# Half of the fourth projection group in step with the first modulation, and the query sums three tiles later

**Profiler page.** How to read it: one execution, slowest core, us unless ns; L and a number is a source line. 1 busy time by engine, 2 the same in 40 slices (tenths; PEclk the granted TensorE clock), 3 DMA queues, 4 the chain that set the end, 5 groups by cost and what they waited for, 6 DMA issues and landing times.

```text
span 2176.7 us, 38390 instructions
## 1 busy us (share of the span) xinstructions
PE 2135.8 (98%) x15214; PEld 1930.7 (89%) x15214; DVE 1131.8 (52%) x2088; ACT 961.2 (44%) x1047; POOL 1662.6 (76%) x676
## 2 busy tenths in 40 slices
PE   7999999999999999999989999999999999999999
PEld 4799999987789988888989999998788998888899
DVE  2149793856555544545563885675666445431010
ACT  3344444473334544444354444437533354444442
POOL 2578688767765999998868886877767579998876
PEclk8999999999999999999999999999999999999999
DMA  9976445445443798898955664554545358966654
GB/s 392 416 273 221 157 158 182 155 145 179 164 150 117 253 365 326 300 349 302 387 189 196 200 210 141 173 164 149 165 160 171 126 187 313 349 202 200 233 181 154
DMA packets 123586, 481.96 MB, mean 221 GB/s; under 512 B 13588, under 2 KB 17972, under 8 KB 110772
## 3 DMA queue, kind: packets, MB, share of 16 engines
q1 hardware_dynamic: 123284, 479.85, 63.0%
q10 hardware_dynamic: 160, 0.13, 0.0%
HBM read 473.49 MB, written 6.31 MB: 220 GB/s over the span
## 4 chain that ended last, share of the span: by engine, by line
PE 40%; POOL 31%; issue 22%; DVE 4%; ACT 1%; DVEq 1%; POOLq 0%; ACTq 0%
POOL wl L559 31%; PE ps L961 13%; PE ps L962 12%; PE ps L963 12%; DVE score L1689 1%; ACT wh L580 0%; DVE cacc L1748 0%; PE ps L1369 0%; POOLq L558 0%; PE ps L1376 0%; DVE top L1696 0%; PE ps L1357 0%; PE ps L1303 0%; DVEq L1695 0%; DVE probs L1711 0%
## 5 line engine op out<-in xcount | busy, mean ns | idle before, releaser
L559 POOL TENSOR_TENSOR wl<-raw,wh 128x1024 fp32r<-128x1024 f32 x672 | 1662.4, 2487 | 501.1 <-ACT wh L580 499.8
L580 ACT CAST wh<-raw 128x1024 fp32r<-128x1024 f32 x672 | 705.6, 1053 | 1109.2 <-PE ps L963 837.2
L961 PE MATMUL ps<-ah,wh 128*128 128x256 f32 x3008 | 864.1, 287 | 8.8 <-issue 5.3
L962 PE MATMUL ps<-al,wh 128*128 128x256 f32 x3008 | 852.7, 283 | 0.0
L963 PE MATMUL ps<-ah,wl 128*128 128x256 f32 x3008 | 852.6, 283 | 0.0
L961 PEld LDWEIGHTS ps<-ah,wh 128*128 128x128 f32 x3008 | 578.8, 192 | 18.5 <-issue 16.6
L962 PEld LDWEIGHTS ps<-al,wh 128*128 128x128 f32 x3008 | 578.9, 192 | 3.6 <-issue 3.4
L963 PEld LDWEIGHTS ps<-ah,wl 128*128 128x128 f32 x3008 | 578.7, 192 | 0.0
L961 PE MATMUL ps<-wh,ah 128*128 128x512 f32 (+1 forms) x832 | 319.7, 384 | 0.9 <-POOL wl L559 0.9
L963 PE MATMUL ps<-wh,al 128*128 128x512 f32 (+1 forms) x832 | 317.1, 381 | 0.0
L962 PE MATMUL ps<-wl,ah 128*128 128x512 f32 (+1 forms) x832 | 317.1, 381 | 0.0
(11 more groups left out here) (284 smaller groups left out, 1600.0 us busy)
## 6 DMA issues: line engine op xcount, KB each, us to landing
raw<-w_piece SPq DMA_DIRECT2D x672, 512.0 KB, 3.4
modw<-w_ada SPq DMA_DIRECT2D x64, 1024.0 KB, 7.6
adaw<-w_first SPq DMA_DIRECT2D x32, 1024.0 KB, 13.1
gbias<-b_gate SPq DMA_DIRECT2D x24, 256.0 KB, 4.5
xs<-xt SPq DMA_DIRECT2D x2, 2048.0 KB, 10.3
skew<-stage SPq DMA_DIRECT2D x8, 256.0 KB, 4.8
bias<-skew SPq DMA_DIRECT2D x2, 1024.0 KB, 8.5
gcb<-grow SPq DMA_DIRECT2D x8, 256.0 KB, 3.8
```

The lines of the kernel that those rows point to most:

```text
L559: nc.gpsimd.tensor_tensor(wl[:, s], raw[:, s], wh[:, s].bitcast(F32), ALU.subtract).then_inc(sem("w_split"), 1)
L580: A.copy(wh[:, s], raw[:, s]).then_inc(sem("w_rounded"), 1)
L961: M.matmul(o, lh, rh, start=start, stop=False, skip_group_check=True)
L962: M.matmul(o, lh, rr, start=False, stop=False, skip_group_check=True)
```

**Starting point.**

| | before |
|---|---|
| median of 3 runs (lowest, highest) | 2177.35 us (2177.11, 2178.42) |
| the profiled execution: its time, its span | 2178.45 us, 2176.7 us |
| granted TensorE clock, mean of full speed | 0.996 |
| busy: TensorE, weight loads, GpSimd | 98%, 89%, 76% of the span |
| busy: VectorE, ScalarE | 52%, 44% |
| DMA, mean | 221 GB/s, 481.96 MB |
| chain that ended last | TensorE 40%, GpSimd 31%, issue 22%, VectorE 4% |

**Task.**

```python
for layer in range(DEPTH):
    shift, scale, gate = jnp.split((cond @ w_ada[layer] + b_ada[layer])[:, None, :], 3, axis=-1)
    h = rms_norm(x, norm_g[layer]) * (1.0 + scale) + shift
    (qkv_a, z_a, beta_raw, alpha_raw, glu_in, z_b, q_c, k_c, v_c, z_c,
     q_i, k_i, w_i, gate_raw) = split_columns(h @ w_in[layer])
    ...
    a_half, b_half = jnp.split(glu_in, 2, axis=-1)
    u = causal_depthwise_conv(a_half * jax.nn.sigmoid(b_half), conv_b_w[layer]) + conv_b_b[layer]
    ...
    q_c = rms_norm(q_c.reshape(bsz, seq, ATT_HEADS, ATT_HEAD_DIM), q_norm_g[layer])
    k_c = rms_norm(k_c.reshape(bsz, seq, ATT_KV_HEADS, ATT_HEAD_DIM), k_norm_g[layer])
    o_c = dsa_sparse_attention(q_c, k_c, v_c, q_i.reshape(bsz, seq, IDX_HEADS, IDX_HEAD_DIM), k_i, w_i, rel_bias)
```

**Change tried.** Half of the columns of glu group 3 (two of four column tiles, in bank 6) is computed in step with the first three quarters, one piece a quarter; that piece holds four tiles of 128 rows by 256 columns, for which the host lays group 3 out anew. The half's last piece and the other half (bank 7) follow behind the fourth quarter. The modulation's turned rows and the scale move from bank 6 to bank 7, and the products of `h` use bank 7 alone. The first load of the parameters is cut to the 64 columns that the modulation needs, the rest loads behind the modulation. ScalarE loads the table of the tanh early. In both layers the query sums, their turn and the index scores stand ahead of tiles 4, 6 and 8 of the first `qkv` group instead of 1, 3 and 5.

```diff
         UNIT_W = (UNIT_A, 7, 11, KT - 1, KT)
-        PIECES_BEHIND = {7: (0, 1), 8: (2,), 9: (3,), 10: (4,), 11: (5,)}
+        PIECES_BEHIND = {7: (0, 1), 8: (2,), 9: (3,), 10: (4,), 11: (5,), 12: (6,)}
         NORM = (2, 0, 1, 3)
...
                 if n == 5:
-                    sp.dma_start(par[:], params).then_inc(sem("par_landed"), 16)
+                    sp.dma_start(par[:, 0, 0:4 * KT], params[:, 0, 0:4 * KT]).then_inc(sem("par_landed"), 16)
...
-                    chunks = [(g, j) for q in range(4) for g in range(3) for j in range(2 * q, 2 * q + 2)]
+                    chunks = [piece for q in range(3) for piece in (
+                        (0, 2 * q), (0, 2 * q + 1), (1, 2 * q), (1, 2 * q + 1), (3, q), (2, 2 * q), (2, 2 * q + 1))]
+                    chunks += [(g, j) for g in range(3) for j in (6, 7)]
+                    chunks += [(3, j) for j in range(3, 8)]
...
                                 if n >= at:
-                                    chunk(6 * ((n - at) // 8) + i)
-                    for i in range(20, 24):
+                                    chunk(7 * ((n - at) // 8) + i)
+                    chunk(23)
+                    sp.dma_start(par[:, 0, 4 * KT:], params[:, 0, 4 * KT:]).then_inc(sem("par_landed"), 16)
+                    sp.dma_start(par[:, 1], params[:, 1]).then_inc(sem("par_landed"), 16)
+                    for i in range(24, 32):
                         chunk(i)
                     masks_load()
                     sp.wait_ge(sem("bias_row"), 2)
                     for h in range(HEADS):
                         sp.dma_start(skew[h], stage[h // 6][:, h % 6, :]).then_inc(sem("skew_stored"), 16)
-                    hc += 24
-                    group("glu", 3, hc)
-                    hc += G_IN
+                    hc += 4 * G_IN
                 else:
...
             root_mean(0)
+            tanh_half(craw[:, 0:1], epsb[:, 0:1])
             act.sem_inc(sem("prep_wT"), 1)
...
                     for q in range(4):
-                        rounds(hc, 2, hc % RING)
+                        rounds(7 * q, 2, 7 * q % RING)
                         h_high(q)
-                        rounds(hc + 2, 4, (hc + 2) % RING)
-                        hc += 6
-                    act.wait_ge(sem("w_used"), hc)
+                        rounds(7 * q + 2, 5 if q < 3 else 4, (7 * q + 2) % RING)
+                    act.wait_ge(sem("w_used"), 23 + RING)
                     A.copy(glt[:], pairv(0)).then_inc(gemm_free[0], 1)
-                    rounds(hc, 2)
-                    act.wait_ge(sem("w_used"), hc + 2)
+                    rounds(27, 2, 3)
+                    act.wait_ge(sem("w_used"), 25 + RING)
                     tanh_half(pairv(1), pairv(1)).then_inc(sem("glt_ready"), 1)
-                    rounds(hc + 2, 2, 2)
-                    act.wait_ge(sem("w_used"), hc + RING)
+                    rounds(29, 2, 1)
+                    act.wait_ge(sem("w_used"), 27 + RING)
                     A.copy(glt1[:], pairv(2)).then_inc(sem("glu_moved"), 1)
-                    rounds(hc + RING, G_IN)
-                    hc += RING + G_IN
+                    rounds(31, 1, 3)
+                    hc += 4 * G_IN
+                    rounds(hc, RING)
+                    hc += RING
                     act.wait_ge(sem("w_used"), hc)
...
                         act.wait_ge(sem("hT_ready"), G_IN * L1)
+                    if n == 0 and layer == 0:
+                        act.wait_ge(sem("par_landed"), 48)
                     if n < 2:
...
                 for c in range(2):
-                    mm = M.matmul(pb[2][:, 8 * q + 4 * c:8 * q + 4 * c + 4], adarow[:, c * P:(c + 1) * P],
+                    mm = M.matmul(pb[3][:, T + 4 * c:T + 4 * c + 4], adarow[:, c * P:(c + 1) * P],
                                   ident[:, 0:P:32], start=True, stop=True)
...
+                    def half_piece(j, half, q):
+
+                        pe.wait_ge(sem("w_split"), j + 1)
+                        high, low = (w[:, j % RING].rearrange("p k g -> p (k g)") for w in (wh, wl))
+                        for kt in range(4 * q, 4 * q + 4):
+                            for c in range(2):
+                                cols = slice((kt - 4 * q) * T + c * P, (kt - 4 * q) * T + (c + 1) * P)
+                                mm = three(ps[:, 6 + half, c * T:(c + 1) * T], (high[:, cols], low[:, cols]),
+                                           (ah[:, kt], al[:, kt]), kt == KT - 1, kt == 0 and c == 0)
+                        mm.then_inc(sem("w_used"), 1)
+
                     def first_piece(q, i, k0=0, k1=HK):
                         part_gemm(hc + i, i // 2, H, 4 * q + HK * (i % 2) + k0, k1 - k0, G_IN, paired=i < 2)
                     for q in range(4):
-                        ahead = {1: (0, 1, 2), 2: (3, 4), 3: (5, 6, 7)} if q < 3 else {}
+                        ahead = {1: (0, 1, 2), 2: (3,), 3: (4,), 4: (5, 6, 7)} if q < 3 else {}
                         for i in range(4):
                             first_piece(q, i)
                             for n in ahead.get(i, ()):
+                                ada_piece(8 * (q + 1) + n)
+                        if q < 3:
+                            hc += 1
+                            half_piece(hc + 3, 0, q)
+                            for n in ahead[4]:
                                 ada_piece(8 * (q + 1) + n)
...
                         hc += 6
-                    part_gemm(hc, 3, H, 0, KT, G_IN)
-                    hc += G_IN
+                    half_piece(hc, 0, 3)
+                    hc += 1
+                    for q in range(4):
+                        half_piece(hc + q, 1, q)
+                    hc += 4
                     gn = [1, 1]
...
-                inside = {0: {1: [turn_misc, qk_sums], 3: [turn_sums], 5: [lambda: index_scores(0)]}, 2: {4: [lambda: turn_probs(0)]},
+                inside = {0: {1: [turn_misc], 4: [qk_sums], 6: [turn_sums], 8: [lambda: index_scores(0)]}, 2: {4: [lambda: turn_probs(0)]},
                           6: {10: [lambda: turn_probs(1)]},
...
                 part = slice(4 * q, 4 * q + 4)
-                scale_ps = pb[2][:, 32:36]
+                scale_ps = pb[3][:, T + 8:T + 12]
                 dve.wait_ge(sem("ada_turned"), q + 1)
                 for n in (SCALE, SHIFT):
                     at = n * KT + 4 * q
                     dst = mods[:, at:at + 4] if n == SHIFT else scale_ps
-                    turned = pb[2][:, 8 * q:8 * q + 8].rearrange("p (c n h) -> p n h c", n=2, h=2)[:, n]
+                    turned = pb[3][:, T:T + 8].rearrange("p (c n h) -> p n h c", n=2, h=2)[:, n]
                     last = V.tensor_tensor(dst.rearrange("p (h c) -> p h c", c=2), turned,
...
                     for kt in range(2 * n, 2 * n + 2):
-                        V.tensor_scalar(ps[:, 6 + n % 2, (kt % 2) * T:(kt % 2 + 1) * T], merged[:, kt],
+                        V.tensor_scalar(ps[:, 7, (kt % 2) * T:(kt % 2 + 1) * T], merged[:, kt],
                                         gsc[:, kt:kt + 1], mods[:, kt:kt + 1], ALU.mult, ALU.add)
                     V.drain()
                 def h_low(n):
                     pair = slice(2 * n, 2 * n + 2)
                     dve.wait_ge(sem("hh_ready"), n + 1)
-                    V.tensor_tensor(al[:, pair], ps[:, 6 + n % 2, :].rearrange("p (c t) -> p c t", t=T),
+                    V.tensor_tensor(al[:, pair], ps[:, 7, :].rearrange("p (c t) -> p c t", t=T),
                                     ah[:, pair].bitcast(F32), ALU.subtract).then_inc(sem("hT_ready"), 1)
+                    V.drain()
...
                 if layer == 0:
+                    dve.wait_ge(sem("par_landed"), 48)
                     dve.wait_ge(sem("glu_moved"), 1)
...
     w_piece = np.ascontiguousarray(np.concatenate(blocks, axis=1))
+    halved = w_piece[0, 3 * G_IN:4 * G_IN].reshape(4, HK, P, HK, 2, T).transpose(4, 0, 2, 1, 3, 5)
+    w_piece[0, 3 * G_IN:4 * G_IN] = halved.reshape(G_IN, P, HK * GW)
     first = f(w_ada)[0, :, :2 * D].reshape(KT // 2, 2, P, 2, 4, GW).transpose(4, 0, 2, 1, 3, 5)
     w_first = np.ascontiguousarray(first.reshape(4 * KT // 2, P, 2, 2, GW))
     misc = np.concatenate([f(w_in)[:, :, COL["ki"]:COL["ki"] + IDIM + HEADS],
```

**Forecast.** The weight queue sets the pace until about 117 us; later, TensorE starves for the fifth ring piece in both layers. Sum: -5 + 9.6 + 1 = about +6 us, 2183 us; range 2179.5 to 2191.

**Outcome.** The edit hardly moved the run time (+0.4%).

| | before | after |
|---|---|---|
| median (lowest, highest), 6 runs each | 2177.89 us (2177.11, 2179.16) | 2186.70 us (2185.65, 2187.51) |
| ratio to before, 95% interval | | 1.004 [1.003, 1.005] |
| span of the profiled execution | 2176.7 us | 2185.6 us |
| granted TensorE clock, mean of full speed | 0.996 | 0.993 |
| busy: TensorE, GpSimd, VectorE, ScalarE | 98%, 76%, 52%, 44% | 98%, 76%, 52%, 44% |

The kernel became 8.8 us slower.

The account below looks back on a forecast made before the run.

Parts of the forecast that it names:

- The front wins about 5 us: First layer, until about 117 us: some 4 us of TensorE idle and 1.0 us of parameters go; glu about 5 us earlier.
- A wait of 4.8 us a layer for the fifth piece: First qkv group, both layers: ScalarE rounds the fifth ring piece later, TensorE starves 4.8 us each, 9.6 us together.
- About 1 us at the turned probabilities: Later index scores and VectorE selection may add a little at the turned probabilities, +1 us in the sum.
- The strongest way to the other side: Fifth piece not late, wait covered in second layer and most of first: 5 us gain, 2172 us; chance of faster 0.07.

**Why the prediction was right.**

The forecast was slower, 2183 us with a range of 2179.5 to 2191; the measured 2186.7 us lies in it, 8.8 us above before where about 6 were forecast. **The main cause is that the later places of the query sums starve TensorE of weights, once in each layer.** ScalarE executes in order. It has rounded four ring pieces of the first qkv group when it stops to wait for the query sums and then their turn, and it rounds the fifth piece only behind them. With the turn ahead of tile 6 instead of tile 3, TensorE used up the four pieces first and waited 4.68 us for the fifth, in both layers, and then ran below full clock, which cost 2.6 us more in the first layer and 2.4 us in the second. The later places alone, put into the kernel before, made it 13.7 us slower (2190.9 against 2177.2 us); with the fifth and sixth piece rounded ahead of that wait, the changed kernel took 2175.5 us instead of 2186.7 us.

- *The front wins about 5 us.* It was argued that the weight transfers set the pace, that a quarter would take 28.8 us for one more half-piece, and that some 4 us of TensorE's idle time and 1 us of a shorter parameter load would go. Right: the first modulation came 1.2 us earlier, a quarter took 28.8 us, TensorE's wait for modulation weights in this stretch went from 3.4 us to nothing, and the copy behind the misc projection began 5.4 us earlier (255.57 against 260.96 us). With the sums back at tiles 1, 3 and 5 in the second layer, and the fifth piece rounded early in the first, the whole kernel was 5.0 us faster than before (2172.6 against 2177.6 us).
- *A wait of 4.8 us a layer for the fifth piece.* It was summed from 4.3 us by which the supply moves, 1.2 us of index scores that no longer stand ahead of the demand, less 0.7 us of slack. It measured 4.68 us. With the places two tiles later instead of three, the same sum gave 2.2 us and 2.0 us were measured.
- *About 1 us at the turned probabilities.* This was the term that was mis-sized. It was argued that the index scores and all of VectorE's selection come later. The index scores did (274.82 against 271.13 us in the first layer), but there the sums of the scores that the selection works on were done 5.1 us earlier (288.4 against 293.6 us), beside a GpSimd that paused between its subtractions. The idle 1.0 us ahead of the turned probabilities stayed 1.0 us in each layer, as before, and VectorE was not what it waited for: in the first layer the probabilities were ready at 314.9 us and were turned from 321.6 us on. What was left out is the clock behind the wait: from 275 to 280 us the granted clock was 0.50, the lower level of 1.2 GHz, though TensorE was busy throughout. It cost 2.6 us in the first layer and 2.4 us in the second. So -5.4 for the front, twice 4.7 for the waits and 5.0 for the clock give 9.0 us, where 8.8 were measured. The forecast sum, about 6 us, lacked the clock; the width of the range took it in.
- *The strongest way to the other side* was that the wait would be covered by other work. It was not covered in either layer.

The Trainium skill's page "TensorE: Matmul & The Clock Gate", section "HAM oscillation — how this bites in real kernels", says that a wait between matmuls can throw the array back to the lower clock, so that the next matmuls start slow. The trace agrees: 0.50 behind the wait of 4.68 us.

VectorE's chain cost nothing in the changed kernel, since TensorE itself was late. With the starvation removed, TensorE waited 2.1 us in the second layer for the convolution that follows VectorE's selection, and part of the gain was lost there: the kernel lay 1.7 us below before (2175.5 against 2177.2 us), where the version with the second layer's places and rounding put back was 5.0 us faster. That wait goes with one instruction of the selection, which began 0.11 us behind a subtraction of GpSimd and took 2.38 us; in the first layer, with the sums as late, it took 0.23 us, and TensorE waited 0.2 us.

**What to carry to other kernels.**

Before a small step is moved later in one engine's order, look who waits for it in order, and what else that engine feeds: here ScalarE waited for the sums and was also the only supplier of the weight ring. The price is the supply's delay less the slack in front of the ring's end, and both can be read from three rows of a timeline: when the supplier resumes, when the piece is ready, when it is wanted. The clock behind the wait comes on top: here 2.4 to 2.6 us for each wait of 4.7 us. A fix that one layer needs should not be put into the loop over all layers: here the convolution made the sums wait in the first layer alone (2.6 us, with the old places in the changed kernel), and the second layer paid for the move with nothing to win.

**What the runs showed of the hardware that was not expected.**

Short gaps of TensorE can cost more than their length, and not always the same. With the sums two tiles later instead of three, a gap of 2.0 us was followed by full clock in the first layer (1.00 from 272 to 276 us) and by a slow stretch in the second (0.58 from 1337 to 1341 us) of one and the same run. Gaps of 2.1 and 2.6 us in other runs were followed by slow stretches, those of 4.7 us in the changed kernel by slow stretches in both layers.

Some small VectorE instructions take as long as GpSimd's large ones when these run. Two rows of VectorE's timeline after, on tiles of the same size, both with two inputs (the first reads `gt` twice):

```profile
260.48 0.17 DVE L1690 SCALAR_TENSOR_TENSOR beg<-gt 128x16 f32<-128x16 f32 x1
...
272.47 2.33 DVE L1704 TENSOR_TENSOR gdec<-gdec,gt 128x16 f32<-128x16 f32 x1
```

The first ran while GpSimd was idle and took 0.17 us. The second began just behind the first of GpSimd's four subtractions (272.38 us, 9.38 us for four) and took 2.33 us, about one subtraction. The Trainium skill's page "SBUF — State Buffer", section "SBUF: two separate sides", says that VectorE and GpSimd share a pair of ports as a lock held for a whole instruction, which VectorE needs for two inputs from SBUF or in a mode that uses two ports; this trace agrees, with 2.33 us against 0.17 us for 16 columns. An instruction with one input was held as well: `madd`, on 128 by 128, took 2.38 us when it began 0.11 us behind the start of a subtraction, and 0.23 us when it began 0.13 us ahead of one, in the two layers of the run with the fifth and sixth piece rounded early. Further on, TensorE waited 2.1 us for VectorE in the one layer and 0.2 us in the other. Not every instruction is held: a search for the eight largest scores (one input) took 0.29 us in that run at 1347.10 us, beside a subtraction that had begun at 1346.81 us.

The chain from the sums to the selection is longer where GpSimd subtracts without a pause. The seven sums of the scores in the first layer, before and after:

```profile
280.80 12.79 DVE L1689 SCALAR_TENSOR_TENSOR score<-rl,tok,score 128x128 f32<-128x128 f32 x7
...
279.58 6.45 DVE L1718 SCALAR_TENSOR_TENSOR score<-rl,tok,score 128x128 f32<-128x128 f32 x6
286.25 2.19 DVE L1718 SCALAR_TENSOR_TENSOR score<-rl,tok,score 128x128 f32<-128x128 f32 x1 [0.22 <-issue]
```

Before, GpSimd subtracted without a pause until 292.6 us, and they took 12.8 us; after, it paused between its subtractions from 281.8 us on, and they took 8.6 us.
